# Final norm of an encoder layer inside the last expert of its mixture, with the last expert's rows finished behind it

### What is the reference?

```python
affinity = softmax(hf @ w_router)                 # hf = rmsnorm(x, norm_ffn)
gate, idx = top_k(affinity.T, cap)                # each expert picks its own tokens
xe = hf[idx]
a = einsum('ecd,edf->ecf', xe, w_gate)
b = einsum('ecd,edf->ecf', xe, w_up)
ye = einsum('ecf,efd->ecd', silu(a) * b, w_down) * gate[..., None]
x = x + zeros_like(hf).at[idx.reshape(-1)].add(ye.reshape(-1, D))
return rmsnorm(x, final_norm)[:, N_META:]         # meta tokens are dropped
```

### What does the change do?

GpSimd loads the twelve tiles of `residual_rows` as soon as the scatter of the last expert but one has landed, through five buffers that lie over the memory of the gathered and the result rows, and stores them to the output. ScalarE and VectorE square and normalise each tile in place between the products of the last expert, from its step 8 to its step 22. These tiles lack the last expert's part, so that expert's 196 rows are made once more: GpSimd gathers them from `residual_rows` as two halves of 98 rows, TensorE turns the last expert's results to rows, VectorE adds them with their gate, the rows are normalised, and GpSimd writes them over those of the output, which grows by the meta rows that are dropped. `final_norm` is loaded during the first expert. For all experts, the results of the expert before are scaled in steps 0 and 1, and the two parts of `xe` and the first products go on column block by column block (`k`); for the first expert the weights' high parts are made ahead of the wait for the gates.

```diff
+HS = SLOTS // 2
+XFR = 5
+ROWS_AT = 6
...
+        xf_a = at("xf_a", [P, 3, D], xg_off)
+        rows_last = at("rows_last", [HS, 2, D], xe_off)
+        R = Region(ye_off)
+        xf_b = R("xf_b", [P, XFR - 3, D])
         g_fin = R("g_fin", [P, D])
-        xf = R("xf", [P, FULL, D])
-        yo = R("yo", [P, FULL, D])
...
+        def xf(k):
+            b = k % XFR
+            return xf_a[:, b, :] if b < 3 else xf_b[:, b - 3, :]
+        def tiles_of(step):
+            return [k for k in range(FULL) if 8 + 5 * k // 4 == step]
+        def half_rows(hh, half):
+            return rows_last[:, hh, :].rearrange("p (q f) -> p q f", q=4)[:, :, half * P:(half + 1) * P]
...
-            def load_expert(e, one, first):
+            def load_piece(e, one, n):
+                sp.wait_ge(lo_done, PIECES * e + n + 1)
...
+                sp.dma_start(dst, src).then_inc(raw_in[n % NRAW], 16)
+            for n in range(PIECES):
+                if n == NRAW:
+                    sp.wait_ge(gather_in, 16 * BLOCKS)
+                load_piece(0, slice(0, 1), n)
+            sp.dma_start(g_fin[:, :], final_norm.partition_broadcast(P)).then_inc(g_in, 16)
+            with sp.Fori(1, N_EXP) as e:
                 for n in range(PIECES):
...
-                load_expert(e, bass.ds(e, 1), False)
-            sp.wait_ge(added, N_EXP + 1)
-            sp.dma_start(g_fin[:, :], final_norm.partition_broadcast(P)).then_inc(g_in, 16)
-            for n in range(FULL):
-                sp.dma_start(xf[:, n, :], acc_d[n * P:(n + 1) * P, :]).then_inc(xf_in[n], 16)
-            for n in range(FULL):
-                sp.wait_ge(y3, n + 1)
-                sp.dma_start(y[n * P:(n + 1) * P, :], yo[:, n, :]).then_inc(y_out, 16)
-            sp.wait_ge(y_out, 16 * FULL)
+                    load_piece(e, bass.ds(e, 1), n)
...
-                act.wait_ge(xg_turned, TURNS * (turn + 1))
                 if turn > 0:
                     act.wait_ge(gu_ready, NF * turn)
                 for k in range(KD):
+                    act.wait_ge(xg_turned, TURNS * turn + k * TURNS // KD + 1)
...
             def result_rows(e, t):
...
             def expert(e, last):
                 for m in range(NF):
                     i = NF * e + m
+                    if e > 0:
+                        for t in range(4 * m, min(4 * m + 4, BLOCKS)):
+                            result_rows(e - 1, t)
                     act.wait_ge(gu_ready, i + 1)
                     act.wait_ge(sum_done, i + CREDIT)
                     src = ps[:, 2 * (m % 2) * BANK:2 * (m % 2 + 1) * BANK].rearrange("p (j n) -> p j n", j=2)
...
                         hidden_hi(e, m - 1)
                     if m < NF - 1:
                         split_hi(e, m + LEAD)
-                    if e > 0 and m < BLOCKS:
...
-                        result_rows(e - 1, m)
+                    if last:
+                        sum_squares(m)
                     act.wait_ge(sum_done, i + 2 + CREDIT)
                     act.activation(sil[:, m % 2, :], gusum[:, m % 2, 0, :], ACT.Silu).then_inc(silu_done, 1)
...
...
                     act.wait_ge(yT_done, i + CREDIT)
                     off = (4 + d % 2) * BANK + SLOTS
                     copy(y_part[:, d % 2, :], ps[:, off:off + SLOTS]).then_inc(ypart_done, 1)
+                    if last:
+                        sum_squares(NF + d)
...
+                    if last and d == 5:
+                        last_squares(0)
                 if last:
-                    for t in range(BLOCKS):
-                        result_rows(e, t)
...
+                    last_squares(1)
+            def sum_squares(step):
+                for k in tiles_of(step):
+                    act.wait_ge(xf_in[k % XFR], 16 * (k // XFR) + 16)
+                    if k > 0:
+                        act.wait_ge(ss3, k)
+                    act.activation(ps[:, 6 * BANK:8 * BANK], xf(k), ACT.Square,
+                                   scale=D ** -0.5, accum_out=ms_f[:, k, :]).then_inc(ss3, 1)
+            def last_squares(half):
+                for hh in range(2):
+                    act.wait_ge(sums_last, 2 * half + hh + 1)
+                    if half == 0:
+                        act.wait_ge(ss3, FULL)
+                    else:
+                        act.wait_ge(ss_last_a, hh + 1)
+                    junk = ps[0:HS, (6 + hh) * BANK:(7 + hh) * BANK].rearrange("p (q c) -> p q c", q=4)
+                    act.activation(junk, half_rows(hh, half), ACT.Square,
+                                   scale=D ** -0.5, accum_out=ss_last[:, half, hh:hh + 1]).then_inc(ss_last_a, 1)
...
+            act.wait_ge(o_ready, NT)
+            for n in range(LEAD):
+                split_hi(0, n)
             act.wait_ge(gates_ready, 1)
             act.wait_ge(spare_rows, 64)
             copy(fours[:, 1, :, :, :], four_times(1)).then_inc(gates_four, 1)
-            act.wait_ge(o_ready, NT)
-            for n in range(LEAD):
-                split_hi(0, n)
             xe_hi_part(0)
...
-            for n in range(FULL):
-                act.wait_ge(xf_in[n], 16)
-                act.activation(yo[:, n, :], xf[:, n, :], ACT.Square,
-                               scale=D ** -0.5, accum_out=ms_f[:, n, :]).then_inc(ss3, 1)
...
+            last_slots = ps[0:HS, BANK:BANK + 4 * N_EXP].rearrange("p (n h o) -> p n h o", n=2, h=2)
+            own.mark(dve.tensor_copy(idx_last[:, :].rearrange("p (h o) -> p h o", o=1), last_slots[:, 0, :, N_EXP - 1:]))
+            own.mark(dve.tensor_copy(gate_last[:, :].rearrange("p (h o) -> p h o", o=1), last_slots[:, 1, :, N_EXP - 1:]))
...
                         split_lo(e, m + LEAD - 1)
+                    if last:
+                        norm_rows(m)
                     dve.wait_ge(silu_done, i + 1)
                     dve.tensor_tensor(hf[:, m % 2, :], sil[:, m % 2, :], gusum[:, m % 2, 1, :],
                                       ALU.mult).then_inc(hf_done, 1)
...
-                    if d > 0:
+                    if d > 0 and not last:
                         turn_results(e, d - 1)
+                    if d == 5 and last:
+                        last_sums(0)
                     dve.wait_ge(ypart_done, i + 1)
                     off = (4 + d % 2) * BANK
+                    if last and d >= 2:
+                        dve.wait_ge(yt_last, d - 1)
                     dve.tensor_tensor(yT[:, d % 2, 0:SLOTS], ps[:, off:off + SLOTS], y_part[:, d % 2, :],
                                       ALU.add).then_inc(yT_done, 1)
-                turn_results(e, KD - 1)
+                    if last:
+                        norm_rows(NF + d)
+                if not last:
+                    turn_results(e, KD - 1)
+                else:
+                    last_sums(1)
+            def norm_rows(step):
+                for k in tiles_of(step - 1):
+                    dve.wait_ge(rstd3, k + 1)
+                    if k == 0:
+                        dve.wait_ge(g_in, 16)
+                    dve.scalar_tensor_tensor(out=xf(k), in0=xf(k), scalar=rstd_f[:, k, :],
+                                             in1=g_fin[:, :], op0=ALU.mult, op1=ALU.mult).then_inc(y3, 1)
+            def last_sums(half):
+                dve.wait_ge(yt_last, 4 * half + 4)
+                if half == 0:
+                    dve.wait_ge(rows_in, 32)
+                for hh in range(2):
+                    rows = half_rows(hh, half)
+                    off = (2 * half + hh) * BANK
+                    src = ps[0:HS, off:off + 512].rearrange("p (q f) -> p q f", q=4)
+                    dve.scalar_tensor_tensor(out=rows, in0=src, scalar=gate_last[:, hh:hh + 1],
+                                             in1=rows, op0=ALU.mult, op1=ALU.add).then_inc(sums_last, 1)
...
-            dve.wait_ge(g_in, 16)
-            for n in range(FULL):
-                dve.wait_ge(rstd3, n + 1)
-                dve.scalar_tensor_tensor(out=yo[:, n, :], in0=xf[:, n, :], scalar=rstd_f[:, n, :], in1=g_fin[:, :],
-                                         op0=ALU.mult, op1=ALU.mult).then_inc(y3, 1)
+            dve.wait_ge(ss_last_a, 4)
+            dve.tensor_tensor(ms_last[:, :], ss_last[:, 0, :], ss_last[:, 1, :], ALU.add).then_inc(ms_last_d, 1)
+            dve.wait_ge(rstd_last_p, 1)
+            for hh in range(2):
+                dve.scalar_tensor_tensor(out=rows_last[:, hh, :], in0=rows_last[:, hh, :], scalar=rstd_last[:, hh:hh + 1],
+                                         in1=g_fin[0:HS, :], op0=ALU.mult, op1=ALU.mult).then_inc(y_last, 1)
...
+            for n in range(2):
+                for hh in range(2):
+                    off = BANK + (2 * n + hh) * N_EXP
+                    ins = pe.transpose(ps[0:HS, off:off + N_EXP], slots[:, n, hh * HS:(hh + 1) * HS],
+                                       ident[0:N_EXP, 0:N_EXP])
             ins.then_inc(slotT_ready, 1)
...
             def expert(e, last):
-                pe.wait_ge(xe_lo_done, KD * (e + 1))
```

(112 more changed lines are left out.)

### What did one profiled run look like?

One profiled execution on the slowest core, in us unless ns is written; L12 is line 12 of the kernel. 1 busy time (PEld: TensorE's weight loads), 2 busy tenths in 40 slices (PEclk: granted clock), 3 DMA queues, 4 the chain that ended last, 5 costly groups with the idle time before them and its releaser, 6 DMA issues.

```text
span 3079.5 us, 49154 instructions
## 1 busy us (share of the span) xinstructions
PE 2903.9 (94%) x19039; PEld 2727.4 (89%) x19039; DVE 1923.2 (62%) x3138; ACT 1513.9 (49%) x2587; POOL 412.1 (13%) x339
## 2 busy tenths in 40 slices
PE   7999999999987993999999999999999999999992
PEld 6888988777865882999999999999999999999992
DVE  6223334766666337677677767767767767777772
ACT  4233323433444222555665655666655656565562
POOL 1000000000001001011211220220221121131114
PEclk9999999999999996999999999999999999999996
DMA  5322221111011443788888888988988888888885
GB/s 157 101 72 73 66 68 33 42 29 29 25 62 44 142 132 102 229 236 258 231 241 237 252 240 240 258 236 232 260 237 234 261 231 240 248 237 241 241 229 183
DMA packets 651293, 532.03 MB, mean 173 GB/s; under 512 B 32599, under 2 KB 634743, under 8 KB 651075
## 3 DMA queue, kind: packets, MB, share of 16 engines
q1 hardware_dynamic: 629570, 499.62, 54.3%
q0 software_dynamic: 21504, 29.37, 4.6%
HBM read 474.35 MB, written 42.86 MB: 168 GB/s over the span
## 4 chain that ended last, share of the span: by engine, by line
PE 76%; DVE 3%; POOL 1%; issue 1%; DMA 1%; ACT 1%; SPq 0%; POOLq 0%; DVEq 0%; ACTq 0%
PE ps L1914 40%; PE ps L1915 18%; PE ps L1591 5%; PE ps L1832 4%; PE ps L1761 3%; PE ps L1723 3%; PE ps L1740 1%; DVE e_df L1278 1%; PE ps L1858 1%; PE ps L1759 1%; PE ps L1774 0%; POOL ms_f L2029 0%; PE ps L1820 0%; PE ps L1850 0%; ACT e_df L904 0%
## 5 line engine op out<-in xcount | busy, mean ns | idle before, releaser
L1914 PE MATMUL ps<-xe,w_hi 128*128 128x392 f32 x4096 | 1195.1, 364 | 21.1 <-DVE xe L1497 21.1
L1915 PE MATMUL ps<-xe,w_lo 128*128 128x196 f32 x4096 | 1034.5, 253 | 0.0
L1478 DVE TENSOR_TENSOR w_lo<-raw,w_hi 128x2048 fp32r<-128x2048 f32 x384 | 875.9, 2285 | 0.0
L1914 PEld LDWEIGHTS ps<-xe,w_hi 128*128 128x128 f32 x4096 | 770.3, 188 | 21.2 <-DVE xe L1497 21.2
L1915 PEld LDWEIGHTS ps<-xe,w_lo 128*128 128x128 f32 x4096 | 784.3, 191 | 0.0
L761 ACT ACTIVATE w_hi<-raw 128x2048 fp32r<-128x2048 f32 x384 | 731.9, 1911 | 23.4 <-DMA raw<-w_down_dram 23.2
L1914 PE MATMUL ps<-hid,w_hi 128*128 128x392 f32 x2048 | 596.8, 364 | 0.0
L1915 PE MATMUL ps<-hid,w_lo 128*128 128x196 f32 x2048 | 516.7, 252 | 0.0
L1915 PEld LDWEIGHTS ps<-hid,w_lo 128*128 128x128 f32 x2048 | 391.4, 191 | 0.0
L1514 DVE TENSOR_TENSOR gusum<-ps,part 128x392 f32<-128x392 f32 x256 | 145.1, 567 | 393.2 <-ACT part L761 393.2
L1914 PEld LDWEIGHTS ps<-hid,w_hi 128*128 128x128 f32 x2048 | 384.4, 188 | 0.0
(11 more groups left out here) (173 smaller groups left out, 3175.5 us busy)
## 6 DMA issues: line engine op xcount, KB each, us to landing
raw<-w_gate_dram SPq DMA_DIRECT2D x128, 1024.0 KB, 5.5
raw<-w_up_dram SPq DMA_DIRECT2D x128, 1024.0 KB, 5.5
raw<-w_down_dram SPq DMA_DIRECT2D x128, 1024.0 KB, 5.8
wqkv<-w_in_dram SPq DMA_DIRECT2D x24, 512.0 KB, 4.1
xt<-x_all_dram SPq DMA_DIRECT2D x12, 512.0 KB, 4.4
v_na<-v SPq DMA_DIRECT2D x64, 96.0 KB, 2.3
mixed_heads<-mix SPq DMA_DIRECT2D x96, 64.0 KB
mixs<-mixed_heads SPq DMA_DIRECT2D x12, 512.0 KB, 3.8
```

The source lines that it names most:

```text
L1478: dve.tensor_tensor(w_lo[:, n % NW, :], raw[:, n % NRAW, :], w_hi[:, n % NW, :].bitcast(f32), ALU.subtract).then_inc(lo_done, 1)
L1914: pe.matmul(out, w_hi[:, slot, cols], x.rearrange("p h n -> p (h n)"), start=first, stop=False)
L1915: return pe.matmul(out[:, 0:SLOTS], w_lo[:, slot, cols], x[:, 0, :], start=False, stop=last)
```

### What were the times without the change?

| what | us |
|---|---|
| median of 3 runs | 3084.55 |
| lowest and highest run | 3081.51 and 3085.98 |
| profiled execution, its own time | 3081.27 |
| its span | 3079.5 |
| TensorE busy | 2903.9 (94%) |
| VectorE busy | 1923.2 (62%) |
| ScalarE busy | 1513.9 (49%) |
| GpSimd busy | 412.1 (13%) |

### What happened to the run time?

The kernel now needs 1.2% less time.

The kernel took 3049.71 us (median of 4 runs, 3047.39 to 3051.2) against 3085.27 us before (median of 4), 35.6 us less: a ratio of 0.9884, interval 0.9867 to 0.9901. The forecast was 3046 us, with 3037 to 3059 as its range.

The account below looks back on a forecast made before the run. The prediction saw a serial 55.7 us tail with TensorE hardly working, and TensorE never resting from 2915 to 3000 us. Terms: 42 + 2.5 - 4 - 2 = 38.5 us saved, so 3046 us, range 3037 to 3059.

Parts of the forecast that it names:

- The tail: Behind TensorE's last product: 55.7 us with TensorE hardly working shrink to a 14 us chain, saving 42 us.
- a chain of 14 us: Behind the last expert: copy and sum, transposes, sums, squares, GpSimd, two multiplies, scatter and end, 14 us in all.
- the 8.6 that the forecast had: Tail chain up to the multiplies: 0.8 copy and sum, 1.0 transposes, 1.4 sums, 1.6 squares, 1.2 GpSimd, 2.6 multiplies.
- the end: Last part of the tail chain: 3.7 us for a scatter and 2 us to the end of the span.
- The early start: First expert: starts some 2.5 us earlier, as its eight pieces need no longer all end before the first product.
- The price in the last expert: Last expert, carrying the tiles' norm: 4 us of stall and 2 us for transposes, set against the savings.
- 4 us of stall: Last expert's DMA: tile transfers want 28 us where 18 are free; weights loaded ahead hide some 6, leaving 4.
- 2 us for transposes: Last expert: sixteen transposes among the last products cost TensorE 2 us.
- its strongest case against itself: Last expert: in-order ScalarE waits for each tile's load, losing 4.64 us for each of twelve: 56 us, about 3099; slower 0.03.
- almost full: Last expert's 4.64 us steps: VectorE busy 3.3 us plus 1.28 per tile; ScalarE 3.0 plus 1.16.

### Why was the prediction right?

In this part the tail is what follows the last copy of `y_part`, the copy that takes over TensorE's last product, and the last expert is the time from its first copy of `part` to that copy.

**The main cause.** The kernel became 35.6 us faster because the norm of the twelve tiles runs under TensorE's products and no longer behind them, and because the last expert's 196 rows are finished apart, so that nothing waits for their scatter. In the traces the tail fell from 55.7 to 16.2 us. With the tiles put back behind the last expert and all else left as changed, the tail was 58.0 us and the kernel took 3087.27 us, as much as before the change (3085.27). By an estimate from the traces, some 15 of these 37.6 us are the price of passing twelve tiles through five buffers (41.0 us, where the kernel before took 26.1 with twelve), and some 23 the place of the norm. The rows finished apart, with the norm behind them, would then leave a tail of some 43 us, 13 less than before; no run shows that share by itself.

**The tail, forecast 42 us, measured 39.5.** The forecast left a chain of 14 us of the 55.7, and 16.2 stand. From the last copy to the issue of the second half of the scatter, 8.5 us passed, near the 8.6 that the forecast had up to the end of the multiplies, but partly by luck: the steps ahead of the multiplies took 4.8 us in place of 6.0 and only one of the two multiplies stood on the chain, while GpSimd let 0.9 us pass ahead of the scatter and 1.4 between the issues of its halves, which the forecast did not have. What was under-sized is the end: from the issue of the second half 7.7 us, not 5.7.

**The early start, forecast 2.5 us, measured 2.5.** The first expert's products begin 20.2 us after the first transposes of the slots in place of 22.7, since TensorE waits for one column block of its rows and not for all eight. The match hides a term: from the turned rows to the first product 3.0 us were won (2.7 in place of 5.7), and 0.5 lost ahead of them, where TensorE makes four more transposes for the last expert's indices and gates. This is read from the two traces alone; it was not run by itself.

**The price in the last expert, forecast 6 us, measured 8.9.** The forecast had two terms: 4 us of stall from crowded DMA queues (28 us of tile transfers, less 18 us in which the queues were free and 6 us hidden by weights loaded ahead), and 2 us for transposes among the down products. The transposes cost 1.4 us. The stall was under-sized: 3.4 us of TensorE standing, 2.8 us of half clock after it, which the forecast had no term for, and a wait of 1.0 us ahead of a transpose. That the crowded queues are the cause was right: with a quarter of the tile bytes and the same work on the engines, the last expert took 108.7 us in place of 116.0. The way by which most of the stall reached TensorE was the one that the prediction kept for its strongest case against itself: a tile's load took 9.07 us on queues that were busy at 0.99 and above, ScalarE waited 4.28 us for it in order, and the last activations of the gate and up products came late. It struck at one tile and not at twelve.

**VectorE and ScalarE almost full: no cost.** The forecast called them almost full in a step of 4.64 us. Both took the added work without delaying one product until 2990 us; TensorE was busy for 72.8 of 72.8 us there. With a quarter of the bytes, the last expert took 1.7 us more than before, and 1.4 of that are the transposes.

**Why it was not worse.** The strongest case against it was one step of 4.64 us lost for each tile, 56 us in all. ScalarE waited for three of the twelve tiles only, for 4.28, 0.52 and 4.18 us, and only the first of these waits stopped TensorE. The weights are split four steps ahead of their use, so late pieces are first paid from that lead: ScalarE stood 5.6 and 3.9 us for the last down weights, the last of them at 3015.8 us, where in the kernel before the DMA share was 0.00 from 3000 to 3018 us, and TensorE stood for 1.0 us of it.

**Where the queues are full, order does not help.** With the squares and multiplies of the seventh and eighth tile moved one step later, TensorE's stop of 3.4 us and the half clock went, and the kernel took 3049.39 us, no less: ScalarE's waits for a down weight and for later tiles reached TensorE through the transposes. With the loads from the sixth tile on issued 4.0 to 11.5 us earlier, ScalarE waited 14.0 us for weights instead, and the kernel took 3051.58 us. What would win the 7 us back is fewer bytes in that stretch; that was shown only with a kernel that leaves bytes out.

With the tiles on GpSimd's queue, the down weights on SyncE's queue landed after 9.3 us instead of 5.7, and after 6.1 with a quarter of the tiles' bytes. The Trainium skill, "DMA: Bandwidth & Descriptors", section "Issuing engines are not separate DMA queues", says that DMAs begun by different engines run on the same 16 DMA engines and interleave. The traces agree with it by these three landing times.

### What carries over to other kernels?

A serial epilogue that reads what earlier stages have long finished can run under the last stage of products, if the part that the last stage still changes is finished apart; here the whole change was worth 35.6 us of 3085. Budget the move by the queues of that stage first, not by the idle time of its engines: at a DMA share of 0.79 before, adding the tiles brought it to 1 and cost some 7 us. And an instruction that waits for a DMA should not stand in an in-order engine's stream ahead of the last link to the products; here a stop of 3.4 us was followed by 2.8 us lost at half clock.

### What did the hardware show unexpectedly?

A stop of TensorE of 3.38 us was followed by 2.8 us lost at a granted clock of 0.50, almost as much again. In the trace of the kernel with two tiles one step later, TensorE's longest stop was 2.1 us and the clock stayed at 1.00; in that of the kernel with the loads ahead, a stop of 6.5 us was followed by a mean clock of 0.55 from 3010 to 3015 us.

GpSimd's addition to a tile's 128 sums takes 0.22 us or over a microsecond, by what VectorE does beside it. Instructions of GpSimd and of VectorE in the kernel after, in order of time:

```profile
2981.42 0.22 POOL L2134 TENSOR_SCALAR ms_f<-ms_f 128x1 f32<-128x1 f32 x1 [5.68 <-ACT ps L1061]
...
2986.03 1.16 POOL L2134 TENSOR_SCALAR ms_f<-ms_f 128x1 f32<-128x1 f32 x1 [2.49 <-ACT ps L1061]
```

```profile
2985.83 1.28 DVE L1600 SCALAR_TENSOR_TENSOR xf_b<-xf_b,rstd_f,g_fin 128x1024 f32<-128x1024 f32 x1
2987.03 0.36 DVE L1566 TENSOR_TENSOR hf<-sil,gusum 128x196 f32<-128x196 f32 x1
```

The slow one, from 2986.03 to 2987.19, ends with VectorE's multiply, 2985.83 to 2987.11, which reads two tensors from SBUF. The Trainium skill, "SBUF — State Buffer", section "SBUF: two separate sides", says that a VectorE instruction with two SBUF inputs and a GpSimd instruction that reads SBUF exclude each other for the whole instruction. The traces agree beyond these rows: all seven slow additions of the kernel after (0.54 to 1.55 us) began while such an instruction of VectorE ran and ended 0.07 to 0.09 us behind it, and of the five of 0.22 to 0.24 us four began while none ran and one in the last 0.11 us of one. No run took it apart.

In the kernel after it delayed no product that the trace shows. In the kernel before it stood on the chain of the tail: each tile's addition but the first met VectorE's multiply of the tile before and ended 0.08 to 0.09 us behind it. Groups of instructions from 3018 to 3079.5 us of that kernel (out<-in, shapes, count | busy us, mean ns of one | idle time before it and who ended it):

```profile
L1559 DVE SCALAR_TENSOR_TENSOR yo<-xf,rstd_f,g_fin 128x1024 f32<-128x1024 f32 x12 | 15.4, 1284 | 32.7 <-POOL rstd_f L1951 32.7
L2029 POOL TENSOR_SCALAR ms_f<-ms_f 128x1 f32<-128x1 f32 x12 | 14.5, 1211 | 10.3 <-ACT yo L1042 9.5
```

The first of the twelve additions took 0.24 us and the others 1.12 to 1.32. A tile passed in 2.06 us, though ScalarE squared one in 1.28 and had squared the last at 3062.1, 10.9 us before the last multiply ended. An estimate from these rows is that an addition which does not meet the multiply would have shortened that tail by some 8 us without moving the norm; this was not run.
